# Encoder block on one core: the prompt's and the sample's mixer and gating stages in one block instead of four

## The edit

The stages no longer open blocks. Each returns functions for the five engines, and one block calls them, so that no barrier is left between the four stages and pieces of one stage can be written between pieces of another. In the changed kernel the lines are other ones: `project` L681 to L683 and L693 to L695, `turn_x` L661, `positions` L752, `over_channels` L764 and L765, `spread` L784, pieces L1291 to L1293 and L1327 to L1329, routing L1348, L1359, L1365, L1370, `phigh` L1421, `plow` L1519, `whigh` L468, `wlow` L472.

1. The sample's rows are loaded after piece 18 of the prompt's chunk 1, once chunk 0's rows are stored and its logits taken; their squares, root, scaling, turns (in PSUM banks 6 and 7) and cuts are laid beside that chunk's pieces 16 to 27, and the first two blocks of `w_in` are loaded after piece 27 and cut at pieces 28 and 30.
2. The last routing of the prompt is laid beside the sample's first five tiles (`LATE`); its turns from the fifth on use banks 4 and 5, and the prompt's top-k begins one tile later.
3. The first two gating pieces of each group are loaded, and cut on ACT and DVE, during the last Fourier rounds; the ring's buffers are now separate tiles. Pieces 0 to 3 of the prompt wait for certain `positions` instead of the block's start.
4. `spread` is done in fp32r: `WT` holds the high parts of the 12 rows and, 32 partitions lower, their low parts, `selr` is a rounded copy of a `sel` with both row groups, and DVE and POOL get one subtraction per chunk, one memset and one copy.
5. Tiles get other places in SBUF, so that what now runs together does not overlap.

```diff
 pick = np.zeros((P, NG, HEADS // 2, 2, HD))
 for g in range(NG):
     for h in range(HEADS):
-            pick[g * HEADS + h, g, h // 2, h % 2] = 1.0
+            for part in (0, LOW_ROWS):
+                pick[part + g * HEADS + h, g, h // 2, h % 2] = 1.0
...
-        WT = at("WT", 186, [NG * HEADS, 1024])
-        sel = at("sel", 190, [NG * HEADS, 2 * NG, P])
+        WT = at("WT", 186, [WROWS, 1024], F32R)
+        sel = at("sel", 190, [WROWS, 2 * NG, P])
+        selr = at("selr", 190, [WROWS, 2 * NG, P], F32R)
...
                     for g in range(NG):
-                            mm = pe.matmul(ps[:, 5 + g, :], sel[:, 2 * g + hp, :], WT[:, c * CH:(c + 1) * CH], start=True, stop=True)
+                        mm = pe.matmul(ps[:, 5 + g, :], selr[:, 2 * g + hp, :], WT[:, c * CH:(c + 1) * CH], start=True, stop=True)
...
                     if m >= RING_P:
                         sp.wait_ge(*piece_used(m - RING_P))
+                    elif s == 0:
+                        sp.wait_ge(f_e, (1, 4, 12, 12)[m])
...
+        LATE = ((3, 4, 5), (6,), (7, 8), (9, 10), (11, 12))
...
+            @block.sync
+            def _(sp):
+                first, second = (m.sync(sp) for m in mixers)
+
+                def beside(m):
+                    if m == PIECES + 18:
+                        sp.wait_ge(r_st, 32 * 4)
+                        sp.wait_ge(r_lg, 1)
+                        second.rows()
+                    if m == PIECES + 27:
+                        second.block(0)
+                        second.block(1)
...
+            @block.tensor
+            def _(pe):
...
+                def in_gating(c, t):
+                    if c == 1 and 23 <= t < 27:
+                        second.turn_x(t - 23)
+
+                def in_tiles(p):
+                    if p < len(LATE):
+                        for t in LATE[p]:
+                            gate0.route(t)
+                first.turn_x(0)
+                first.turn_x(1)
+                first.tiles(nothing)
+                first.transforms()
+                gate0.pieces(in_gating)
+                second.tiles(in_tiles)
+                second.transforms()
+                gate1.pieces(nothing)
...
+            @block.vector
+            def _(dve):
...
+                def in_gating(c, t):
+                    if c == 1 and t in (16, 17):
+                        second.square(2 * (t - 16) + 1)
+                    if c == 1 and t == 19:
+                        second.inverse(0)
+                    if c == 1 and t in (20, 21):
+                        second.scaled(t - 20)
+                    if c == 1 and 24 <= t < 28:
+                        second.low(t - 24)
+                        if t < 26:
+                            second.scaled(t - 22)
+                    if c == 1 and t in (28, 30):
+                        second.block((t - 28) // 2)
```

More of the change, by code:

```diff
@@ L173 @@
 TILES = [tiles_of(s) for s in range(2)]
+Stage = namedtuple("Stage", "sync gpsimd tensor scalar vector")
+Loads = namedtuple("Loads", "rows block start body")
+Turns = namedtuple("Turns", "turn_x tiles transforms")
+Highs = namedtuple("Highs", "square root high block start tiles transforms")
+Lows = namedtuple("Lows", "square inverse scaled low block start tiles transforms")
+Pieces = namedtuple("Pieces", "piece pieces route")
 def classes_apart(s, g):
@@ new lines, in tensor, with three, gate_piece, branch_piece @@
+            def tensor(pe):
+                def three(out, k, tiles, w, xhigh, xlow):
+                    pe.matmul(out, w[0], xhigh, start=k == 0, stop=False)
+                    pe.matmul(out, w[0], xlow, start=False, stop=False)
+                    return pe.matmul(out, w[1], xhigh, start=False, stop=k == tiles - 1)
+                def gate_piece(c, t, m):
+                    q = part(c, PART_OF[t])
+                    high, low = piece_view(t, phigh, m), piece_view(t, plow, m)
+                    if q >= BANKS:
+                        pe.wait_ge(*part_free(q - BANKS))
+                    for k in range(KT):
+                        mm = three(bank(q), k, KT, (high[:, k, :], low[:, k, :]), X[:, c, k, :], XL[:, c, k, :])
+                    mm.then_inc(m_mm, 1)
+                def branch_piece(c, t, m):
+                    high, low = piece_view(t, phigh, m), piece_view(t, plow, m)
+                    pe.wait_ge(f_cut, 4 * (chunk0 + c + 1))
+                    for q, first, tiles in ((part(c, PART_OF[t]), 0, 2), (part(c, PART_OF[t] + 1), 2, F_GROUPS)):
@@ L1227, in gate_piece @@
                         if q >= BANKS:
                             pe.wait_ge(*part_free(q - BANKS))
-                        for k in range(KT):
-                            mm = three(bank(q), k, KT, (high[:, k, :], low[:, k, :]), X[:, c, k, :], XL[:, c, k, :])
+                        for k in range(tiles):
+                            mm = three(bank(q), k, tiles, (high[:, first + k, :], low[:, first + k, :]),
+                                       fh[s][:, first + k, :], flow[s][:, c, first + k, :])
@@ new lines, in logits @@
+                def logits(R):
+                    if R == 0:
+                        pe.wait_ge(r_wr, 1)
+                        pe.wait_ge(r_wrz, 1)
+                    pe.wait_ge(*turned_out(KT * R + 6))
+                    pe.wait_ge(*turned_out(KT * R + 7))
+                    for k in range(KT):
+                        for i in range(4):
+                            mm = pe.matmul(ps[32 * i:32 * i + 32, route_bank(R, 6), 0:P], wrg[:, k, :], xn2T[s][:, k, i * P:(i + 1) * P],
+                                           start=k == 0, stop=k == KT - 1)
+                    mm.then_inc(r_lg, 1)
@@ L1312, in _, with pieces @@
+                def pieces(beside):
                     for c in range(nch):
@@ L1547, in encoder, with choices @@
-        mixer(0)
-        gating(0)
-        mixer(1)
-        gating(1)
+                            beside(c, t)
+                def choices():
+                    dve.wait_ge(r_aev, chunk0 + nch)
+                    for k in range(3 * (CAPS[1] // 8)):
+                        top_step(dve, 1, k)
+                    join_halves(dve)
+                    for r in range(2):
+                        dve.wait_ge(r_iT, r + 1)
+                        dve.tensor_copy(gate[r][:, :], ps[0:CAPS[r], r, 0:E])
+                        dve.tensor_copy(idx[r][:, :], ps[0:CAPS[r], r, E:2 * E]).then_inc(r_fin, 1)
+                    dve.wait_ge(r_fin, 2)
```

1632 lines of the change are left out of this document (859 added, 773 removed).

## The computation

```
xn   = rmsnorm(x, norm1_g)
q, k, v (3 x 768), u (768) = split(xn @ w_in)
att  = merge of three dilated sliding-window attentions by their softmax denominators   # 256 wide
four = real part of a 2-D DFT of u over positions and the 128 channels of each of 6 groups
ga, gf = sigmoid(xn @ w_gate + b_gate)
x    = x + (ga * (att @ w_attn_br) + gf * (four @ w_four_br)) @ w_out
x    = x + expert_choice(rmsnorm(x, norm2_g), w_router, ...)     # 16 experts pick 2T/16 tokens each by top-k
y    = rmsnorm(x, final_g)
```

## The kernel as it stood

| | |
|---|---|
| median of 3 runs | 3107.31 us (3106.09 to 3110.0) |
| the profiled execution | 3108.49 us, span 3106.7 us |
| mean granted TensorE clock | 0.978 of full |
| busy share | PE 96%, PEld 85%, DVE 61%, ACT 47%, POOL 5% |
| mean DMA rate | 182 GB/s |

### One profiled run, no edit

How to read it: one execution, slowest core, us unless ns; L and a number is a source line. 1 busy time by engine, 2 the same in 40 slices (tenths; PEclk the granted TensorE clock), 3 DMA queues, 4 the chain that set the end, 5 groups by cost and what they waited for, 6 DMA issues and landing times.

```text
span 3106.7 us, 44928 instructions
## 1 busy us (share of the span) xinstructions
PE 2976.3 (96%) x17588; PEld 2650.7 (85%) x17588; DVE 1888.8 (61%) x2710; ACT 1457.8 (47%) x1931; POOL 170.5 (5%) x176
## 2 busy tenths in 40 slices
PE   8999999999779899599999999999999999999997
PEld 7887947888668788499999999999999999999996
DVE  4332234344267543487777777778777777777877
ACT  3322313333233232365555556556555555655655
POOL 0000000001100000200000100100000100110000
PEclk9999999999889999799999999999999999999999
DMA  5212104335243133667777777777777776787776
GB/s 177 70 49 69 45 6 130 102 95 176 82 161 98 32 105 129 212 227 245 226 252 249 237 233 247 241 238 244 244 224 254 248 236 234 245 244 235 247 242 245
DMA packets 487556, 565.35 MB, mean 182 GB/s; under 512 B 23851, under 2 KB 398259, under 8 KB 487340
## 3 DMA queue, kind: packets, MB, share of 16 engines
q1 hardware_dynamic: 474748, 518.24, 51.4%
q0 software_dynamic: 12720, 45.88, 5.5%
HBM read 524.59 MB, written 39.47 MB: 182 GB/s over the span
## 4 chain that ended last, share of the span: by engine, by line
PE 56%; DVE 1%; ACT 1%; DMA 0%; issue 0%; POOL 0%; POOLq 0%; DVEq 0%; ACTq 0%
PE ps L1695 26%; PE ps L1697 12%; PE ps L1729 4%; PE ps L1730 4%; PE ps L1733 4%; PE ps L1731 4%; PE ps L1734 4%; PE ps L1678 0%; PE ps L1680 0%; ACT fsquare L1814 0%; DMA xgS<-normed,idx_inS 0%; DVE early L1891 0%; ACT wh L1755 0%; DVE wl L1830 0%; DVE raw L1891 0%
## 5 line engine op out<-in xcount | busy, mean ns | idle before, releaser
L1695 PE MATMUL ps<-xsplit,wh 128*128 128x384 f32 x4096 | 1168.2, 360 | 2.7 <-DVE xsplit L1837 2.7
L1697 PE MATMUL ps<-xsplit,wl 128*128 128x192 f32 x4096 | 1028.7, 251 | 0.0
L1830 DVE TENSOR_TENSOR wl<-raw,wh 128x2048 fp32r<-128x2048 f32 x384 | 876.6, 2283 | 90.7 <-ACT wh L1755 89.6
L1755 ACT ACTIVATE wh<-raw 128x2048 fp32r<-128x2048 f32 x384 | 733.8, 1912 | 310.1 <-PE ps L1734 295.8
L1697 PEld LDWEIGHTS ps<-xsplit,wl 128*128 128x128 f32 x4096 | 785.9, 192 | 0.6
L1695 PEld LDWEIGHTS ps<-xsplit,wh 128*128 128x128 f32 x4096 | 770.5, 188 | 3.5 <-issue 2.9
L1772 ACT ACTIVATE low<-ps 128x384 f32<-128x384 f32 x256 | 125.7, 491 | 435.1 <-PE ps L1697 435.1
L1846 DVE TENSOR_TENSOR gu<-ps,low 128x384 f32<-128x384 f32 x256 | 142.8, 558 | 220.6 <-ACT low L1772 220.6
L1438 DVE TENSOR_TENSOR plow<-praw,phigh 128x1024 fp32r<-128x1024 f32 x96 | 118.9, 1238 | 162.3 <-ACT phigh L1343 162.0
L1729 PE MATMUL ps<-wh,hsplit 128*128 128x512 f32 x508 | 200.2, 394 | 1.8 <-DVE wl L1830 1.8
L1730 PE MATMUL ps<-wh,hsplit 128*128 128x512 f32 x508 | 198.3, 390 | 0.0
(11 more groups left out here) (263 smaller groups left out, 4316.5 us busy)
## 6 DMA issues: line engine op xcount, KB each, us to landing
raw<-in_w_exp_gate_dram SPq DMA_DIRECT2D x128, 1024.0 KB, 5.4
raw<-in_w_exp_up_dram SPq DMA_DIRECT2D x128, 1024.0 KB, 7.9
raw<-in_w_exp_down_dram SPq DMA_DIRECT2D x128, 1024.0 KB, 6.9
wraw<-in_w_in_dram SPq DMA_DIRECT2D x24, 1024.0 KB, 5.2
praw<-in_w_gate_dram SPq DMA_DIRECT2D x96, 256.0 KB, 3.1
praw<-in_w_out_dram SPq DMA_DIRECT2D x48, 256.0 KB, 2.9
praw<-in_w_four_br_dram SPq DMA_DIRECT2D x24, 384.0 KB, 3.5
xres<-in_x_dram POOLq DMA_DIRECT2D x3, 2048.0 KB, 11.0
```

The lines of the kernel that those rows point to most:

```text
L1695: pe.matmul(ps[:, bank, 0:2 * CAP], wh[:, q % AHEAD, tile], xsplit[:, k, :, :].rearrange("p s t -> p (s t)"), start=k == 0, stop=False)
L1697: mm = pe.matmul(ps[:, bank, CAP:2 * CAP], wl[:, q % AHEAD, tile], xsplit[:, k, 0, :], start=False, stop=k == KT - 1)
L1755: act.activation(cut_part(wh, q), raw_part(q), ACT.Copy).then_inc(w_high, 1)
L1830: dve.tensor_tensor(cut_part(wl, q), raw_part(q), cut_part(wh, q).bitcast(F32), ALU.subtract).then_inc(w_cut, 1)
```

## Timing with the edit

Change in run time: -2.6%.

The changed kernel takes 3027.72 us (median of 4 runs, 3026.53 to 3030.03) against 3107.11 before (4 runs, 3106.09 to 3110.0): ratio 0.9742, 95% interval 0.9729 to 0.9755. It is 79.4 us faster; 3026 had been forecast. The span of the profiled execution fell from 3106.7 to 3024.7 us, by 82.0.

| stretch, by PE | before | after | change | predicted |
|---|---|---|---|---|
| start to Fourier rounds | 389.2 | 389.5 | +0.3 | 0 |
| prompt's Fourier rounds to first piece | 80.0 | 57.6 | -22.4 | -22.9 |
| prompt's pieces | 360.5 | 360.2 | -0.3 | -0.4 |
| last piece to the sample's first Q tile | 63.2 | 15.6 | -47.6 | -47.7 |
| sample's tiles | 162.8 | 161.5 | -1.3 | +0.4 |

What follows compares the result with a forecast made beforehand. PE, busy 96% of the span, was taken as the bound, so only its waits and half-clock time could go. 13.5 + 13.0 + 44.1 + 13.0 = 83.6 us gave a 3023.7 median; with missed margins 3026 us, range 3018 to 3042.

Steps and rivals of the forecast that it cites:

- The prompt's Fourier rounds: Prompt's Fourier rounds: fp32r `spread` saves 8.4 us and three slow `positions` groups save 5.1, 13.5 us in all.
- Fourier to gating: Prompt's Fourier rounds to gating: 10.2 us of waits and 2.8 of half clock go, 13.0 us.
- The prompt's gating to the sample: Prompt's last piece to the sample's tiles: of 63.2 us only 15.5 stay; less turns coming back, 44.1 us saved.
- The margin of the third block: Sample's first tiles: the third block's cut is ready about 1 us ahead of the tile that needs it.
- The sample's Fourier rounds: Sample's Fourier rounds to gating: first piece 11.4 us earlier, 1.9 of half clock gone, less 0.3: 13.0 us.
- the sum of DVE's chain: Sample's Fourier rounds: DVE's `fourier`, `merge` and low part up to the last `over_channels` make 16.4 us.
- The clock still falls: Fourier rounds: 5.1 us in the prompt and 1.9 in the sample are lost, 3033 us; chance 20%.
- DVE falls behind: Sample's first tiles: DVE's cuts slow beside POOL's multiplies, costing 9 us, 3035 us; chance 13%.
- The rows come too late: Chunk 1: scaled rows not ready at piece 23, half of the 26.7 us wait returns, 3039 us; chance 5%.
- the pieces starve: Chunk 1: pieces 19 to 31 land late behind other loads, costing 97 us, 3122 us; chance 3%.
- the sum of 83.6 us: Whole kernel: total saving of the four parts, 13.5 + 13.0 + 44.1 + 13.0 us.

Runs made afterwards that it cites:

- run 1: Changed kernel with the old plain fp32 `spread` of 12 rows put back: 3041.78 us.
- run 2: Changed kernel with `spread` in plain fp32 but keeping its 44 rows, so only the type differs: 3035.67 us.
- run 12: Changed kernel with the fp32r `spread` on the 12 high rows alone, low parts of the merge weights left out: 3027.59 us.
- run 3: Changed kernel with the first two gating pieces still loaded early but cut behind the last Fourier round: 3039.1 us.
- run 4: Changed kernel with the first two gating pieces both loaded and cut behind the Fourier rounds, without a barrier: 3049.84 us.
- run 5: Changed kernel with the prompt's last routing ahead of the sample's tiles instead of beside them: 3041.66 us.
- run 6: Changed kernel with the sample's rows loaded and normed behind the prompt's last piece, without a barrier: 3043.66 us.
- run 7: Changed kernel with first pieces, routing and norm in the old order, without barriers; fp32r `spread` and early loads of two `w_in` blocks stay: 3074.31 us.
- Run 8: Changed kernel with, in the sample's Fourier rounds, the first two pieces' low parts ahead and the second `merge` behind the fifth `fourier`: 3025.18 us.
- run 9: The changed kernel itself, unaltered, measured again beside the kernel before: 3028.56 us.

## Looking back

### Why the prediction was right, and where its terms were off

**The prompt's Fourier rounds (13.5 us): right, with one term 0.8 off.** A `spread` took 0.89 us, not 0.68: 7.5 us instead of 8.4. The prediction took three times the 0.227 us of a long row of matmuls; in the trace, the three starts and the next instruction's lie 0.34, 0.24 and 0.32 us apart, so that each end of so short a row costs some 0.1 more. All three slow groups went. The reason given named two things at once, the plain fp32 product and its 12 rows; runs 1, 2 and 12 part them. With 44 rows the plain product keeps the clock, and with 12 rows the short fp32r product keeps it too.

**Fourier to gating (13.0 us): right.** Both waits went, and the first piece ran at full clock. Runs 3 and 4, which undo it for both groups, show loads and cuts with about half of their 22.1 us each. The third piece did not wait.

**The prompt's gating to the sample (44.1 us): right.** 15.6 us against 15.5 predicted. The prediction did not say how much of the old stretch was barrier and how much order. Runs 5, 6 and 7 do: the routing is worth 13.9, the norm 15.9, and barriers with the blocks' earlier loads 17.7. The margin of the third block was 0.4 us, not 1, so this part holds narrowly; the 0.57 us that its cut lost beside POOL (below) are about what is missing.

**The sample's Fourier rounds (13.0 us): right in what sets the end, 1.1 too large in size.** The term that was off is the sum of DVE's chain, which left no gaps: PE's wait of 2.23 us for the third `fourier`, the slow group behind it, and ACT's high part of piece 0, for which DVE then waited 1.07, put the end at 23.3 us. Run 8 shows the chain: with DVE's work moved, the stretch is 19.1.

**The rivals.** *The clock still falls* came true in the sample alone, in one group of the changed kernel's profile, where it cost 1.5 us in itself. The rule of the Trainium skill named in the prediction (TensorE: Matmul & The Clock Gate, "A second HAM failure mode: psum-queue depth-cycling") agrees here: the group at 0.61 follows a wait of 2.23 us. But it does not come each time: of the eight profiles with this wait (the changed kernel, runs 3 to 7, 9 and 12) six have the slow group, and runs 9 and 12 do not. The rounds of run 9 take 22.2 us, 1.1 less than 23.3: DVE's chain hides part of the loss.

*DVE falls behind* did not happen, and its price was worked out from a wrong picture: DVE at half speed for as long as POOL is busy. In the traces, where a DVE cut (two SBUF inputs) and a POOL multiply meet, the one that starts second is longer, by a little less than the time for which the first one still runs, and the first keeps its length. The long cut began at 831.14, while the multiply of 829.42 ran for another 0.70 us, and took 0.57 longer; the multiply of 833.28 began 0.72 us ahead of the cut's end and took 0.59 longer than 2.40. In the earlier trace rows the `plow` began at 697.52 with 1.57 us of this multiply still to run, and took 1.42 longer than 1.23:

```profile
696.69 2.40 POOL L1211 TENSOR_TENSOR xn<-xn,g 128x1024 f32<-128x1024 f32 x1 [91.69 <-ACT xn L1368]
```

The Trainium skill (GPSIMD Engine Reference, "8. Key points") has the direction right. The tile began 0.4 us after the cut, so nothing was lost.

*The rows come too late* and *the pieces starve* did not happen: no turn and no piece of chunk 1 waits, and PE is busy all 162.30 us from 645 to 807.3. How far the loads could be delayed before they bind was not tried.

The sample's tiles are 1.3 us shorter where 0.4 longer was expected. That is luck of the profiled execution. Near their end PE waits about 3 us for a turned score, and the clock granted in the 7 us behind this wait was 0.76 in the kernel before and 1.00 in the changed kernel's profile, but 0.57 in the profile that run 9 took of the same changed kernel, whose tiles take 164.1 us. Seven us at 1.00 instead of 0.76 are 1.7 us of work, which is the whole difference. The windows of the kernel before, of the changed kernel and of run 9:

```profile
1034.14:1041.14 7.00, 7.00 (x49) 6.20 (x50) 2.01 (x4) 0.77 (x2) 0.00 (x0) 0.76 0.00 0
```

```profile
964.38:971.38 7.00, 7.00 (x62) 6.36 (x63) 4.46 (x9) 0.77 (x2) 0.00 (x0) 1.00 0.12 24
```

```profile
964.74:971.74 7.00, 7.00 (x38) 6.21 (x40) 3.83 (x8) 0.41 (x2) 0.00 (x0) 0.57 0.00 0
```

So the sum of 83.6 us against 82.0 in the span is right through parts that are each within 2 us, with errors of both signs. How close it came is in part luck: against run 9's profile the span fell by 79.1 (to 3027.6).

### What to carry to other kernels

Cut a gap between two stages into what is loaded, what is computed in a chain and what is only a barrier, by the idle rows of the engine that sets the end; here the barrier ahead of the sample was worth at most 17.7 of 79.4 us. Most of the rest came from laying loads and chains beside stages that had room for them; in chunk 1, DVE and ACT were under half busy. When such a chain has been laid beside other work, list what is next in each queue with its margin, since the margin left may be as small as 0.4 us. Where an engine's chain becomes the bound, look for work in it that nobody waits for yet: moving one `merge` and two cuts gave another 3 to 4 us in its stage.

### What the runs showed of the hardware that was not expected

A stretch without any idle time of PE lost the clock: 0.66 between 420 and 425 us, behind six records of a plain fp32 product with 12 of 128 rows that lasted 2.8 us. The same product with 44 rows, 20 of them zeros, lasted as long and left the clock at full speed (run 2), and so did 12 rows for 0.89 us (run 12). Whether the fall comes depends on the run, too: in the prompt's rounds two of four spreads were followed by it in run 1, three of four in the kernel before. The same holds behind a wait: six profiles of eight have a slow group behind the wait of 2.23 us, and behind the same wait of 2.75 us for a turned score the changed kernel was granted 1.00 in one profile and 0.57 in the other.

A VectorE subtraction of two SBUF tiles and a GpSimd multiply did not slow each other evenly where they met: the second to start took longer by most of the overlap (1.42 of 1.57 us, 0.57 of 0.70, and 0.59 of 0.72 where GpSimd came second), and the first kept its length. So the order of the two starts decided which engine paid.
